# A two-layer block pair in fp32r digits: the seventh block product by digits, and the first matrix's low digits on GpSimd

## What was changed

The seventh block product goes by digits as well. For it ScalarE makes the high digits of a third sum (`t_hi[2]`, one more activation of 128x1024 for each tile), VectorE its low digits (128x1024) and the low digits of a 128x256 part of the hidden rows (`dve_hidden_last`), and TensorE has six fp32r matmuls of 512 columns instead of two fp32 ones. The low digits of the tiles ff1.2 to ff1.7 (two halves of 128x2048 each) move from VectorE to GpSimd. There are seven such ff2 tiles and six such ff1 tiles in each of the four MLPs.

```diff
--- before.py
+++ after.py
@@ -147,7 +147,7 @@
 SPLITS = [f"in{c}" for c in range(N_IN)] + ["up_nsa", "up_ret"] + ["out0", "out1"]
 LAST = 7
 SEVEN = ("", "A.", "B.")
-DIGIT_SUMS = 2
+DIGIT_SUMS = 3
 DIGIT_FORMS = 2 + DIGIT_SUMS
 
 
@@ -201,6 +201,7 @@
 
 
 POOL_SPLITS = [f"in{c}" for c in range(N_IN)] + ["out0", "out1", "dso0", "dso1"]
+POOL_SPLITS += [f"{pre}ff1.{n}" for pre in SEVEN for n in range(2, LAST + 1)]
 
 
 class Signal:
@@ -371,7 +372,7 @@
                          for n, (buffer, _, at) in enumerate(SUMS_AT[part_][:DIGIT_SUMS])]
     t_sums["B."], t_lows["B."] = t_sums["A."], t_lows["A."]
     s_sum = [work[:, 4096 + 2048 * n:5120 + 2048 * n] for n in range(2)]
-    S_WIDTH = 256 * DIGIT_FORMS
+    S_WIDTH = 4 * 256
     s_lo = [digits(f"s_lo{n}", "work", 4096 + 2048 * n, S_WIDTH)[:, :] for n in range(2)]
     s_hi = [digits(f"s_hi{n}", "work", 5120 + 2048 * n, S_WIDTH)[:, :] for n in range(2)]
     y_sums = {"": big[:, 7440:7952], "A.": big[:, 6144:6656], "B.": big[:, 6144:6656]}
@@ -475,6 +476,7 @@
     hid_turned = sig("hid_turned")
     t_summed, form_hi, form_lo = sig("t_summed", 4 * LAST), sig("form_hi", DIGIT_FORMS * LAST), sig("form_lo", DIGIT_FORMS * LAST)
     s_summed, s_high, s_low = sig("s_summed", LAST), sig("s_high", LAST), sig("s_low", LAST)
+    last_low = sig("last_low", LAST)
     form_used, seven_read, y_copied = sig("form_used", 4 * LAST), sig("seven_read", 1), sig("y_copied", 1)
     hid_rows = [hT[:, 2 * t:2 * t + 2, :].rearrange("p k t -> p (k t)") for t in range(TT)]
     ff2_ready, ff2_saved = sig("ff2_ready", 4), sig("ff2_saved", 4)
@@ -785,7 +787,7 @@
                     for o, v in ((bank[4], 1), (bank[1], 0)):
                         for u in range(2):
                             mm(o, hid_hi[:, s + 2 * u + v, 0:P], w[:, u, v, 0:BANK], False, final and u == 1 and v == 0)
-                sh, sl, sums_ = s_hi[n % 2], s_lo[n % 2], s_sum[n % 2]
+                sh, sl = s_hi[n % 2], s_lo[n % 2]
 
                 def by_digits(o, form, hi, low, stop, signal):
                     for u in range(2):
@@ -798,17 +800,14 @@
                 by_digits(bank[7], 0, right_hi[:, :, 0, :], w[:, :, 0, BANK:D], final, form_used)
                 pe.wait_ge(form_lo.sem, st.at(form_lo, DIGIT_FORMS * m + 3))
                 by_digits(bank[3], 1, t_hi[0], t_lows[pre][0], final, form_used)
-                if DIGIT_SUMS > 1:
-                    pe.wait_ge(form_lo.sem, st.at(form_lo, DIGIT_FORMS * m + 4))
-                    by_digits(bank[2], 3, t_hi[1], t_lows[pre][1], final, form_used)
-                else:
-                    pe.wait_ge(t_summed.sem, st.at(t_summed, 4 * m + 3))
-                    for u in range(2):
-                        mm(bank[2], s_form(sums_, 3, u), t_sums[pre][1][:, u, :], first and u == 0, final and u == 1,
-                           form_used if u == 1 else None)
-                pe.wait_ge(t_summed.sem, st.at(t_summed, 4 * m + 4))
+                pe.wait_ge(form_lo.sem, st.at(form_lo, DIGIT_FORMS * m + 4))
+                by_digits(bank[2], 3, t_hi[1], t_lows[pre][1], final, form_used)
+                pe.wait_ge(last_low.sem, st.at(last_low, m + 1))
+                pe.wait_ge(form_lo.sem, st.at(form_lo, DIGIT_FORMS * m + 5))
                 for u in range(2):
-                    mm(bank[6], hid_f[:, s + 2 * u + 1, P:S], t_sums[pre][2][:, u, :], first and u == 0, False)
+                    f = s + 2 * u + 1
+                    products(bank[6], hid_hi[:, f, P:S], hid_lo[:, f, P:S], t_hi[2][:, u, :], t_lows[pre][2][:, u, :],
+                             first and u == 0, False, None)
 
             def seven_open(n):
 
@@ -1283,14 +1282,21 @@
         eng.tensor_tensor(w_lo[n % RING][:, c], ring[n % RING][:, c], w_hi[places[name][h]][:, 0:width].bitcast(F32), ALU.subtract) \
             .then_inc(st.up(signal), 1)
 
-    def lower_columns(st, dve, tiles, splits, name, h):
+    def lower_columns(st, eng, tiles, splits, name, h):
 
         n, nth, c = tiles.index(name), splits.index(name), slice(h * S, (h + 1) * S)
-        dve.wait_ge(w_hi_ready.sem, st.at(w_hi_ready, 2 * nth + h + 1))
-        dve.tensor_tensor(w_lo[n % RING][:, :].rearrange("p (k n) -> p k n", k=KT)[:, :, c],
+        signal, _ = lower_digits(name, splits)
+        eng.wait_ge(w_hi_ready.sem, st.at(w_hi_ready, 2 * nth + h + 1))
+        eng.tensor_tensor(w_lo[n % RING][:, :].rearrange("p (k n) -> p k n", k=KT)[:, :, c],
                           ring[n % RING][:, :].rearrange("p (k n) -> p k n", k=KT)[:, :, c],
                           w_hi[(PLACES if splits is SPLITS else PLACES2)[name][h]][:, :].rearrange("p (k n) -> p k n", k=KT).bitcast(F32), ALU.subtract) \
-            .then_inc(st.up(w_lo_ready), 1)
+            .then_inc(st.up(signal), 1)
+
+    def pool_mlp_seven(st, pool, pre, tiles, splits):
+
+        for n in range(2, LAST + 1):
+            for h in range(2):
+                lower_columns(st, pool, tiles, splits, f"{pre}ff1.{n}", h)
 
     def form_free(st, eng, tiles, pre, n, nth):
 
@@ -1317,9 +1323,9 @@
         form_free(st, act, tiles, pre, n, 2)
         act.wait_ge(t_summed.sem, st.at(t_summed, 4 * m + 2))
         act.activation(right_hi, blocks(ring[at % RING][:, :])[:, :, :, BANK:D], ACT.Copy).then_inc(st.up(form_hi), 1)
-        if DIGIT_SUMS > 1:
-            act.wait_ge(t_summed.sem, st.at(t_summed, 4 * m + 3))
-            act.activation(t_hi[1], t_sums[pre][1], ACT.Copy).then_inc(st.up(form_hi), 1)
+        for i in range(1, DIGIT_SUMS):
+            act.wait_ge(t_summed.sem, st.at(t_summed, 4 * m + 2 + i))
+            act.activation(t_hi[i], t_sums[pre][i], ACT.Copy).then_inc(st.up(form_hi), 1)
 
     def act_hidden_forms(st, act, pre, n):
 
@@ -1386,7 +1392,7 @@
         at, m = tiles.index(f"{pre}ff2.{n}"), seventh(pre, n)
         w, lo = blocks(ring[at % RING][:, :]), blocks(w_lo[at % RING][:, :])
         forms = [(1, lo[:, :, :, 0:BANK], w[:, :, :, 0:BANK], col_hi), (3, lo[:, :, :, BANK:D], w[:, :, :, BANK:D], right_hi)]
-        forms += [(2 * i + 2, t_lows[pre][i], t_sums[pre][i], t_hi[i]) for i in range(DIGIT_SUMS)]
+        forms += [((2, 4, 5)[i], t_lows[pre][i], t_sums[pre][i], t_hi[i]) for i in range(DIGIT_SUMS)]
         for i in which:
             nth, low, v, hi = forms[i]
             dve.wait_ge(form_hi.sem, st.at(form_hi, DIGIT_FORMS * m + nth))
@@ -1413,6 +1419,13 @@
         dve.wait_ge(hid_hi_ready.sem, st.at(hid_hi_ready, FB // 2 * mlp_nth(pre) + 2 * n + 2))
         dve.tensor_tensor(lo, h, hi.bitcast(F32), ALU.subtract).then_inc(st.up(hid_lo_ready, 2), 2)
 
+    def dve_hidden_last(st, dve, pre, n):
+
+        s = 4 * (n % 2)
+        hi, lo, h = (v[:, s:s + 4, :].rearrange("p (u v) t -> p u v t", v=2)[:, :, 1, P:S] for v in (hid_hi, hid_lo, hid_f))
+        dve.wait_ge(hid_hi_ready.sem, st.at(hid_hi_ready, FB // 2 * mlp_nth(pre) + 2 * n + 2))
+        dve.tensor_tensor(lo, h, hi.bitcast(F32), ALU.subtract).then_inc(st.up(last_low), 1)
+
     def dve_hidden_low(st, dve, pre, f):
 
         at = hid_slot(2 * f)
@@ -1433,17 +1446,13 @@
         dve_hidden_sums(st, dve, pre, 0)
         dve_hidden_first(st, dve, pre, 0)
         dve_hidden_sums_low(st, dve, pre, 0)
+        dve_hidden_last(st, dve, pre, 0)
         dve_form_lows(st, dve, tiles, pre, 0, range(3, DIGIT_FORMS))
         for n in range(1, LAST):
-            ahead = f"{pre}ff1.{n + 1}"
-            lower_columns(st, dve, tiles, splits, ahead, 0)
-            if n == 1:
-                lower_columns(st, dve, tiles, splits, ahead, 1)
             dve_hidden_sums(st, dve, pre, n)
             dve_hidden_first(st, dve, pre, n)
-            if n > 1:
-                lower_columns(st, dve, tiles, splits, ahead, 1)
             dve_hidden_sums_low(st, dve, pre, n)
+            dve_hidden_last(st, dve, pre, n)
             dve_form_sums(st, dve, tiles, pre, n)
             dve_form_lows(st, dve, tiles, pre, n, range(DIGIT_FORMS))
         lower_half(st, dve, tiles, splits, f"{pre}ff2.{LAST}", 0)
@@ -2122,6 +2131,7 @@
                 pool.wait_ge(pool_step.sem, st.at(pool_step, st.count[pool_step]))
         for name in [f"in{c}" for c in range(9, N_IN)] + ["out0", "out1"]:
             lower_split(st, pool, TILES, SPLITS, name)
+        pool_mlp_seven(st, pool, "", TILES, SPLITS)
 
 
     CH = 4
@@ -3404,13 +3414,16 @@
     def pool_tail(pool, st):
 
         pool.wait_ge(form_used.sem, DEPTH * form_used.per_layer)
-        for v in (b4, magtab[:, :, 0:1]):
-            pool.memset(v, 0.0).then_inc(st.up(zeroed), 1)
+        pool.memset(b4, 0.0).then_inc(st.up(zeroed), 1)
+        pool.wait_ge(tile_used.sem, Where(DEPTH - 1).value(tile_used, TILES.index(f"ff2.{LAST - 1}") + 1 + RING))
+        pool.memset(magtab[:, :, 0:1], 0.0).then_inc(st.up(zeroed), 1)
         pool.wait_ge(ple_added.sem, st.at(ple_added, 0))
         pool.memset(states[:, :, :, 0:1].rearrange("p r j k -> p (r j) k"), 0.0).then_inc(st.up(zeroed), 1)
```

(2 more changed lines are left out.)

## The computation

```python
D_MODEL, SEQ, D_FF = 1024, 256, 4096

# first block, per layer i (2 layers)
h = rmsnorm(x, norm_mlp[i])
x = x + jnp.square(jax.nn.relu(h @ w_ff1[i])) @ w_ff2[i]

# second block, per layer i (2 layers)
def sq_relu_mlp(x, w1, w2):
    return jnp.square(jax.nn.relu(x @ w1)) @ w2
x = layer_norm(ALPHA * x + sq_relu_mlp(x, mlp_w1[i], mlp_w2[i]), ln_ffn_g[i], ln_ffn_b[i])
```

## Where the time went without the edit

| what | value |
|---|---|
| time, median of 3 runs | 1449.52 us (1448.3 to 1464.26) |
| span of the profiled execution | 1445.8 us |
| TensorE busy | 1414.5 us (98%) |
| VectorE busy | 1092.6 us (76%) |
| ScalarE busy | 815.7 us (56%) |
| GpSimd busy | 289.4 us (20%) |
| granted TensorE clock | full speed in all 40 slices |
| loop of layer 0's MLP, 264 to 380 us: TensorE, VectorE, ScalarE, GpSimd busy | 116.00, 106.25, 75.71, 0.00 us |
| low digits of half a ff1 tile on VectorE | 2.28 to 2.29 us |
| low digits of half a tile on GpSimd (other stages, 12 of them) | 4.79 us in the mean, 4.55 to 6.10 us |

### One profiled run, no edit

The page is one execution under the profiler, slowest core; times in us unless marked ns, Lnnn a source line. Parts: engine busy times, 40 slices in busy tenths (PEclk is TensorE's granted clock), DMA queues, the critical chain, the costliest instruction groups (busy, mean ns, idle before and its releaser), DMA issues.

```text
span 1445.8 us, 20133 instructions
## 1 busy us (share of the span) xinstructions
PE 1414.5 (98%) x8416; PEld 1188.4 (82%) x8416; DVE 1092.6 (76%) x1326; ACT 815.7 (56%) x998; POOL 289.4 (20%) x109
## 2 busy tenths in 40 slices
PE   7999999999999999999999999999999999999997
PEld 5788888888877788888889788688888888888886
DVE  5337667989952365859999769878998857689988
ACT  4565636666445553646657356656666326277662
POOL 4598150000028695410000000000000005000000
PEclk9999999999999999999999999999999999999999
DMA  8833336555546642445756443305565453155551
GB/s 306 302 122 122 139 128 222 204 202 193 189 144 236 214 148 91 156 168 199 234 179 200 167 162 110 137 28 206 204 219 189 151 203 117 46 207 210 207 194 68
DMA packets 121227, 250.28 MB, mean 173 GB/s; under 512 B 15041, under 2 KB 27057, under 8 KB 121009
## 3 DMA queue, kind: packets, MB, share of 16 engines
q1 hardware_dynamic: 120872, 248.90, 48.9%
q10 hardware_dynamic: 264, 0.10, 0.0%
HBM read 247.94 MB, written 1.05 MB: 172 GB/s over the span
## 4 chain that ended last, share of the span: by engine, by line
PE 80%; DVE 11%; ACT 5%; issue 1%; POOL 1%; DMA 1%; DVEq 0%; ACTq 0%
PE psum L522 77%; PE psum L529 4%; DVE w_lo L1283 2%; POOL w_lo L1283 1%; DVE w_lo L1290 1%; DVE w_lo L1393 1%; DVE big L1381 1%; DVE x L1462 1%; ACT w_hi_big L1319 1%; DMA ring<-in_mlp_w 1%; DVE ring L1381 1%; ACT s_hi L1327 1%; DVE big L2962 1%; ACT w_hi_tmp L1253 1%; ACT w_hi_tmp L1263 0%
## 5 line engine op out<-in xcount | busy, mean ns | idle before, releaser
L522 PE MATMUL psum<-ht_hi,w_lo 128*128 128x256 f32 x960 | 279.7, 292 | 5.5 <-ACT work L1337 4.1
L522 PE MATMUL psum<-w_lo,ht_hi 128*128 128x512 f32 (+1 forms) x576 | 222.2, 389 | 0.8 <-DVE w_lo L1283 0.8
L522 PEld LDWEIGHTS psum<-ht_hi,w_lo 128*128 128x128 f32 x960 | 180.0, 187 | 15.5 <-issue 14.4
L522 PEld LDWEIGHTS psum<-w_lo,ht_hi 128*128 128x128 f32 x576 | 108.4, 188 | 22.1 <-DVE w_lo L1283 1.3
L522 PE MATMUL psum<-ht_lo,w_hi_tmp 128*128 128x256 f32 x448 | 125.1, 279 | 0.0
L522 PE MATMUL psum<-ht_lo,w_hi_rows 128*128 128x256 f32 x448 | 125.0, 279 | 0.0
L522 PE MATMUL psum<-ht_hi,w_hi_tmp 128*128 128x256 f32 x448 | 124.8, 279 | 0.0
L522 PE MATMUL psum<-ht_hi,w_hi_rows 128*128 128x256 f32 x448 | 124.8, 279 | 0.0
L1283 POOL TENSOR_TENSOR w_lo<-ring,w_hi_work 128x2048 fp32r<-128x2048 f32 x12 | 57.5, 4789 | 250.3 <-ACT w_hi_work L1263 250.3
L1310 ACT ACTIVATE w_hi_work<-ring 128x2048 fp32r<-128x2048 f32 x28 | 53.6, 1915 | 74.1 <-DMA ring<-in_w_ff 39.1
L522 PEld LDWEIGHTS psum<-ht_lo,w_hi_tmp 128*128 128x128 f32 x448 | 85.2, 190 | 5.8 <-issue 5.7
(11 more groups left out here) (443 smaller groups left out, 3935.4 us busy)
## 6 DMA issues: line engine op xcount, KB each, us to landing
ring<-in_w_ff SPq DMA_DIRECT2D x32, 2048.0 KB, 8.0
ring<-in_mlp_w SPq DMA_DIRECT2D x32, 2048.0 KB, 8.4
ring<-in_w_in SPq DMA_DIRECT2D x19, 2048.0 KB, 7.8
ring<-in_w_out SPq DMA_DIRECT2D x4, 2048.0 KB, 7.7
ring<-in_w_ple_gate SPq DMA_DIRECT2D x4, 2048.0 KB, 7.8
ring<-in_sb_ssm_w_in SPq DMA_DIRECT2D x4, 2048.0 KB, 8.1
ring<-in_dsa_w_in SPq DMA_DIRECT2D x3, 2048.0 KB, 8.0
ring<-in_w_up_nsa SPq DMA_DIRECT2D x2, 2048.0 KB, 8.1
```

The lines of the kernel that those rows point to most:

```text
L522: ins = pe.matmul(o, lhsT, rhs, start=start, stop=stop)
```

## Forecast, written ahead of the run

The prediction took TensorE to bound the kernel, never idle in the MLP loop. Its terms summed as 1449.5 - 8.7 + 11 - 4 + 1 = 1448.8 us; likeliest 1448 us, range 1437 to 1460.

## Measured

Run time went up by 7.6%.

The changed kernel takes 1560.12 us (median of 4 runs, 1557.16 to 1562.45) against 1449.28 us (median of 4): 7.6% slower, ratio 1.0758, interval 1.0719 to 1.0796. The forecast was 1448 us with a range of 1437 to 1460. The profiled execution has a span of 1560.7 us; before it was 1445.8.

The account below looks back on a forecast made before the run.

Parts of the forecast that it names:

- the cost of the move: MLP loop: moving low digits from VectorE to idle GpSimd buys nothing directly, as TensorE bounds; no cost term in the sum.
- The fit: MLP loop: GpSimd's two halves at 4.8 us fit a step of some 21.4 us, ready before TensorE asks.
- The seventh product: TensorE, 28 tiles: six fp32r matmuls at 1.40 us replace two fp32 at 1.71 us, saving 8.7 us in all.
- One more activation ahead of the Relu: MLP loop: 0.95 us more of ScalarE before the Relu freeing bank 0; estimated loss 11 us over some 20 steps.
- The entries of the MLPs: Four MLP entries: first Relu in time without VectorE's 4.6 us of low digits, gaining 4 us; small extra waits cost 1 us.
- The slower kernel that the prediction named: MLP loop: ScalarE delay holds TensorE 0.95 us every step, 23 us over 24 steps less savings of 9 and 4: 1460 us.

## Looking back

### Why the prediction was wrong

The main cause of the 111 us: a GpSimd instruction that reads on-chip memory (SBUF) and a VectorE instruction with both operands there exclude each other, and with that VectorE became the engine that sets the length of a step, that is, of one pass of the loop over the MLP's tiles. Moving the low digits of the first matrix to GpSimd, without anything else of the change, took the kernel from 1448.77 to 1520.05 us. Spare subtractions on GpSimd in two of the four MLPs, used by nobody, with VectorE's work untouched, gave 1514.08 us; memsets of the same total length gave 1448.47 us.

- The step that failed is the cost of the move. The prediction held that TensorE bounds the kernel, that moving the low digits buys nothing but takes 4.6 us of work off VectorE, and that GpSimd's two halves of 4.8 us fit a step of 21.4 us. It put the cost of the move at nothing because GpSimd was idle. The fit was right and beside the point: no instruction ever waited for GpSimd's digits of the first matrix. But each GpSimd instruction held one VectorE instruction until it was done: with GpSimd's running from 332.35 to 337.10 us, a VectorE instruction worth 0.69 us lasted from 332.73 to 337.65. VectorE gave up 4.57 us in each step and stood still for 8.6 us instead (4.4 and 4.2 us in the step at 314 to 339 us). With 16.7 us of its own work a step became 25.3 us there, against 21.7 us in the mean before. Over some 24 such steps, 4.2 us each (25.9 less 21.7, measured in the first layer) are an estimated 101 of the 111 us. What was not free was what GpSimd shares with an engine that was busy 106 of 116 us.
- The Trainium skill, page "SBUF — State Buffer", section "SBUF: two separate sides", states an exclusive lock on a port pair: a GpSimd instruction takes it, or a VectorE instruction with two SBUF inputs, the latter only against a GpSimd instruction that reads SBUF. The run with subtractions (1514.08 us) agrees with the lock, and the one with memsets (1448.47 us) with the condition on reading.
- The seventh product was to save 0.31 us of TensorE's time for each tile, 8.7 us in all. That was right in size: six fp32r matmuls took 1.41 us where the two fp32 ones had taken 1.71 us. In the changed kernel it gives nothing, since TensorE no longer sets the step: in the first layer's loop, 264 to 414 us, it was busy 129.64 of 150 us, VectorE 146.98.
- One more activation ahead of the Relu was to cost 11 us. The wait was the right one and the term too small. With the seventh product by digits and the low digits back on VectorE the kernel took 1458.5 us, 9.7 us above 1448.77; with a saving of 8.4 us that is a loss of 18 us. In the profiled execution TensorE's waits for the Relu went from 6.6 to 18.9 us, and its busy time rose by 1.6 us instead of falling by 8.4 us, as matmuls behind longer waits ran at the lower of the clock's two levels, 1.2 GHz (mean granted clock 0.992 against 0.998); the prediction had no term for this. The seventh product by digits was no gain, then, but a loss of 0.6%.
- The entries of the MLPs were to gain 4 us because VectorE has nothing ahead of the hidden sums there. At the first layer's entry GpSimd's first two instructions (249.25 and 253.85 us) held the first two hidden sums instead, 4.83 and 4.82 us for 0.42 us of work each, and ScalarE could start on their high digits at 259.86 us, where before it had started at 255.29.
- The two halves of the change make each other worse. Alone they cost 10 and 71 us, together 111. With the fp32 product and GpSimd's low digits the step was 24.45 us; the digits add 1.5 us of VectorE's own work (1.13 us of `t_lo`, the low digits of a tile's sum, and 0.34 us of hidden digits), and once VectorE sets the step, that is 1.4 us in each of some 24 steps (24.45 to 25.9), 34 of the 40 us between the run with GpSimd's digits alone and the changed kernel. Before the change VectorE had room for this work.
- The slower kernel that the prediction named, with a ScalarE delay of 0.95 us in every step and 1460 us, is near what the digits do alone (1458.5 us), but it is not what happened.

How the hold-up reaches TensorE can be read in the waits of the whole kernel: VectorE's hidden sums (sums of blocks of the hidden rows, which the seven products need) come late (ScalarE waited 127.4 us for them, 24.0 before), after them ScalarE starts on the tile's high digits late, behind those stands the Relu that frees PSUM bank 0, and TensorE waits for that, 83.8 us against 4.1 in its largest group of matmuls. TensorE's granted clock is 0.93 in the mean of the first layer's loop (264 to 414 us), full before. One such stall, in the windows of 1 us and the timeline of the kernel after (in the first the clock is the number behind the busy times, full speed being 2.4 GHz):

```profile
317.00:318.00 1.00, 0.00 (x0) 0.00 (x0) 0.97 (x2) 1.00 (x1) 0.00 (x0) 1.00 0.00 0
318.00:319.00 1.00, 0.00 (x0) 0.00 (x0) 0.96 (x2) 1.00 (x2) 0.00 (x0) 0.55 0.00 0
...
323.00:324.00 1.00, 1.00 (x6) 1.00 (x6) 1.00 (x2) 0.69 (x1) 0.23 (x1) 0.50 0.00 0
```

```profile
320.70 0.55 PE L524 MATMUL psum<-ht_hi,w_lo 128*128 128x256 f32 x1 [4.56 <-ACT work L1343]
```

TensorE had stood still since 316.1 us, the clock fell to 1.2 GHz soon after 318, and the first matmuls behind the stall, until some 324.5 us, came at a distance of 0.21 instead of 0.12 us. In the next microsecond, 325 to 326, the clock was full again. What the lower clock costs in the changed kernel was not measured apart and stays open. In this step it delayed nothing that VectorE waited for: the Relu of that half started at 328.53 and its high digits were done at 330.46, while VectorE was held in its `t_lo` until 331.0.

The sign could have been seen in the trace of the kernel before, in a stage outside the change in which GpSimd made low digits. GpSimd, then VectorE:

```profile
49.11 4.63 POOL L1283 TENSOR_TENSOR w_lo<-ring,w_hi_hT 128x2048 fp32r<-128x2048 f32 x1
53.71 4.63 POOL L1283 TENSOR_TENSOR w_lo<-ring,w_hi_work 128x2048 fp32r<-128x2048 f32 x1
```

```profile
49.33 0.96 DVE L1773 TENSOR_TENSOR work<-psum,work 64x128 f32<-64x128 f32 x5 [20.32 <-PE psum L529]
...
53.62 2.55 DVE L1858 TENSOR_REDUCE tiny<-scr 128x36 f32<-128x2304 f32 x1 [0.27 <-ACT scr L1617]
56.83 2.66 DVE L1773 TENSOR_TENSOR work<-big,tiny 128x512 f32<-128x512 f32 x2 [0.66 <-ACT tiny L1229]
```

Beside GpSimd's instructions the five products with one operand in PSUM took 0.2 us each and a reduction with one input ran at some 1.1 ns a column, with no sign of a hold-up. The pair of 128x512 with both operands in on-chip memory, issued at 56.83, ended only at 59.49, 2.66 us for some 1.3 us of work: GpSimd had finished at 58.34.

### What to carry to other kernels

Before work goes from VectorE to an idle GpSimd, look up which VectorE instructions will run beside it: if they take two operands from on-chip memory and GpSimd's instruction reads there, each GpSimd instruction is paid for by VectorE at up to its full length, 4.2 to 4.4 us here for 2.28 us of work given away. A trace of the kernel before may have a stage where both already work, as this one had; compare there the lengths of the same instruction with and without GpSimd at work beside it. And price a change's parts by the engine that will set the step afterwards: there was room for 1.5 us more of VectorE's work in a step before, and it cost 1.4 us once VectorE had become the slowest.

### What the runs showed of the hardware

- A GpSimd subtraction of 128x2048 (4.6 to 5.1 us) and a VectorE instruction with two operands in on-chip memory do not run together: a VectorE instruction that starts second ends only after GpSimd's has ended. Hidden sums of 0.42 us lasted up to 4.8 us, `t_lo` instructions of 1.22 us up to 5.6 us. A GpSimd instruction that started while VectorE was in a `t_lo` took 5.06 us instead of 4.63.
- Beside GpSimd's subtractions, VectorE products with one operand in PSUM took 0.2 us each for 64x128, and a reduction with one input 2.55 us for 2304 columns, with no sign of a hold-up; they were not run without GpSimd.
- GpSimd memsets, which only write, left VectorE's instructions as they were (1.22 and 2.29 us beside five memsets in 5.00 us), and the kernel at 1448.47 us.
- TensorE: an fp32 matmul of 128x512 holds it for 0.855 us (1.71 for two), an fp32r one for 0.235 us (1.41 for six), so that three of the latter are cheaper than one of the former by 0.15 us. Behind stalls of 2.76 us and of 4.56 us the granted clock was 0.50 (1.2 GHz) for some microseconds, and fp32r matmuls of 256 columns came at a distance of 0.21 us instead of 0.12.
